# Reordering the front of a decoder trunk with expert retrieval: output projection, second head norm, and one more modulation tile

### Which function is being tuned?

```python
for layer in range(2):
    mod = silu(c) @ ada_w[layer] + ada_b[layer]              # 1024 x 6144
    sh1, sc1, g1, sh2, sc2, g2 = split(mod, 6)
    h = rms_norm(x, norm_mix_g[layer]) * (1 + sc1) + sh1
    if layer == 0:
        q, k, v, u = split(h @ ab_w_in)                      # 4 x 512 columns
        q, k = rms_norm per head (8 heads of 64)
        y = concat(dilated_attention(q, k, v), multiscale_pool(u)) @ ab_w_out
    else:
        y = short_gated_conv(h) @ conv_w_out
    x = x + g1 * y
    h = rms_norm(x, norm_ffn_g[layer]) * (1 + sc2) + sh2
    # PEER: 8 heads, top 16 of 128 x 128 experts; each expert a row of u and of v
    q = h @ peer_w_q; top-16 of each half's scores; top-16 of the 256 sums -> expert, gate g
    act = gelu(einsum('td,thkd->thk', h, u_tab[expert]))
    x = x + g2 * einsum('thk,thkd->td', g * act, v_tab[expert])
```

### Which lines change?

`GAP_TILES` names tile (1, 0), the first modulation tile of the second layer. It leaves the lane that computes it between the gathers; its `modpart` (two 1 MB loads through the weight ring, summed by TensorE) now stands in the front behind the output projection, and its `mod` behind the first half's second norm. The output projection's two `out` stages now stand ahead of `mod` of (0, 9), which follows the new `modpart`. `pool` and `poolout` of the second half come directly behind that; `qknorm` of the second half moves behind the norm and its transposes, and the `qkT` transposes behind the first query and key. The two halves of `modsum` are now chosen by the order of the tiles and no longer by the tile's parity.

```diff
--- before.py
+++ after.py
@@ -54,6 +54,8 @@
 POOL_TILES = [(1, 2), (1, 3), (0, 10), (0, 11)]
 PIECES = 4
 
+GAP_TILES = [(1, 0)]
+
 SHARED = 4
 ROW_PARTS = (2, 5)
 COLUMN_PARTS = {0: 0, 1: 1, 3: 2, 4: 3}
@@ -70,7 +72,7 @@
 
     def mods(layer, parts):
 
-        tiles = [2 * part + half for part in parts for half in range(2)]
+        tiles = [2 * part + half for part in parts for half in range(2) if (layer, 2 * part + half) not in GAP_TILES + POOL_TILES]
         steps = [("modpart", layer, tiles[0])]
         for this, after in zip(tiles, tiles[1:]):
             steps += [("modpart", layer, after), ("mod", layer, this)]
@@ -186,11 +188,12 @@
     order += [("score", 0, 0), ("mod", 0, 5), ("pool", 0), ("score", 0, 1), next(d), ("in", 0, 1), ("probT", 0, 0), next(d)]
     order += [("poolout", 0), ("value", 0, 0), ("mod", 0, 6), ("in", 1, 1), next(d), ("probT", 0, 1), next(d)]
     order += [("value", 0, 1), ("outp", 0, 0), ("mod", 0, 7), ("attout", 0), ("in", 3, 1), next(d), next(d), ("attT", 0)]
-    order += [("mod", 0, 8), next(d), ("outp", 0, 1), next(d), ("mod", 0, 9), ("out", 0, 0), ("qknorm", 1), ("out", 0, 1)]
-    order += [("qkT", 1, 0), ("qkT", 1, 1), ("pool", 1), ("poolout", 1)]
-    order += [("outread", 0, 0), ("outread", 0, 1), ("norm", 0, 1)] + [("mod", *tile) for tile in POOL_TILES[:2]] + normed(0, 1)[1:]
+    order += [("mod", 0, 8), next(d), ("outp", 0, 1), next(d), ("out", 0, 0), ("out", 0, 1)]
+    order += [("modpart", *GAP_TILES[0]), ("mod", 0, 9), ("pool", 1), ("poolout", 1)]
+    order += [("outread", 0, 0), ("outread", 0, 1), ("norm", 0, 1), ("mod", *GAP_TILES[0])] + [("mod", *tile) for tile in POOL_TILES[:2]]
+    order += normed(0, 1)[1:] + [("qknorm", 1)]
     first = routing(0, [0])[:-1]
-    order += queries(0, [0]) + first[:-1] + [("in", 2, 1)] + queries(0, [1]) + first[-1:]
+    order += queries(0, [0]) + [("qkT", 1, 0), ("qkT", 1, 1)] + first[:-1] + [("in", 2, 1)] + queries(0, [1]) + first[-1:]
     order = whole([s for s in order if s[0] not in sum(parts.values(), ())])
     order += replicas(0) + [("mod", *tile) for tile in POOL_TILES[2:]]
     lane([("wg", 0, 0)] + routing(0, [1]), 0, 3)
@@ -207,9 +210,9 @@
         name, *w = stage
         c = w[0] % CHUNKS
         if name == "modpart":
-            return [(S0 if w[1] // 2 == 5 else T0 if w[0] else 2, stage)]
+            return [(S0 if w[1] // 2 == 5 else 0 if tuple(w) in GAP_TILES else T0 if w[0] else 2, stage)]
         if name == "mod":
-            if tuple(w) in POOL_TILES:
+            if tuple(w) in POOL_TILES + GAP_TILES:
                 return [(3, stage)]
             return [(S1 if w[1] // 2 == 5 else T1 if w[0] else 3, stage)]
         if name == "normT":
@@ -377,7 +380,7 @@
         def sums_of(layer, i):
 
             if (layer, i) not in POOL_TILES:
-                return modsum[:, i % 2, :]
+                return modsum[:, summed_tiles.index(("mod", layer, i)) % 2, :]
             return {(1, 2): ring[:, 5, 2 * NT:3 * NT], (1, 3): ring[:, 5, 3 * NT:4 * NT],
                     (0, 10): grow[:, 1, 0:NT], (0, 11): grow[:, 1, NT:D]}[layer, i]
 
@@ -977,7 +980,7 @@
                 before = summed_tiles.index(("mod", layer, i)) - 2
                 if before >= 0:
                     wait_full(act, *summed_tiles[before])
-                nc.scalar.activation(modsum[:, i % 2, :], bank_of("modpart", layer, i)[:, :], ACT.Copy)\
+                nc.scalar.activation(sums_of(layer, i), bank_of("modpart", layer, i)[:, :], ACT.Copy)\
                     .then_inc(free_of("modpart", layer, i), 1)
 
             def mod_(layer, i):
@@ -1189,10 +1192,10 @@
                     k = 4 * half + q
                     scale = silu32[:, k, 31:32]
                     if k == 0:
-                        last = nc.vector.tensor_scalar(modsum[:, i % 2, :], w[:, q, :], scale, None, ALU.mult)
+                        last = nc.vector.tensor_scalar(sums_of(layer, i), w[:, q, :], scale, None, ALU.mult)
                     else:
-                        last = nc.vector.scalar_tensor_tensor(out=modsum[:, i % 2, :], in0=w[:, q, :], scalar=scale,
-                                                              in1=modsum[:, i % 2, :], op0=ALU.mult, op1=ALU.add)
+                        last = nc.vector.scalar_tensor_tensor(out=sums_of(layer, i), in0=w[:, q, :], scalar=scale,
+                                                              in1=sums_of(layer, i), op0=ALU.mult, op1=ALU.add)
                     if q < 3:
                         link(last)
                 last.then_inc(mod_added, 1)
```

### Where does the old version spend its time?

How to read it: one execution, slowest core, us unless ns; L and a number is a source line. 1 busy time by engine, 2 the same in 40 slices (tenths; PEclk the granted TensorE clock), 3 DMA queues, 4 the chain that set the end, 5 groups by cost and what they waited for, 6 DMA issues and landing times.

```text
span 1679.9 us, 19525 instructions
## 1 busy us (share of the span) xinstructions
PE 1158.4 (69%) x6632; PEld 482.7 (29%) x6632; DVE 1086.1 (65%) x2444; ACT 470.7 (28%) x1495; POOL 696.4 (41%) x624
## 2 busy tenths in 40 slices
PE   5986787767675667677656688766676665556665
PEld 2444442223222224343213266322222211101100
DVE  2675566755565585766686664766566777777744
ACT  1312352322232232222233221232233322323221
POOL 0897334533433343334343322334344444444441
PEclk8997778777777777778878789877777767677666
DMA  9965899999999999999999999999999999999995
GB/s 377 353 238 200 324 337 413 421 421 422 420 421 421 421 421 420 421 421 418 421 421 421 420 412 420 418 421 421 419 421 419 413 422 419 416 421 421 421 417 228
DMA packets 94007, 667.85 MB, mean 398 GB/s; under 512 B 10556, under 2 KB 11068, under 8 KB 14036
## 3 DMA queue, kind: packets, MB, share of 16 engines
q0 software_dynamic: 76032, 545.29, 78.7%
q1 hardware_dynamic: 17876, 121.32, 18.1%
HBM read 665.52 MB, written 1.05 MB: 397 GB/s over the span
## 4 chain that ended last, share of the span: by engine, by line
DMA 46%; PE 26%; DVE 16%; issue 5%; ACT 5%; POOL 1%; ACTq 0%; DVEq 0%; SPq 0%; POOLq 0%
DMA t_ring<-in_uv,t_ids 42%; DVE t_ring L1374 6%; PE p_t L887 5%; PE p_a L942 4%; PE p_b L942 3%; PE p_a L869 3%; PE p_b L869 2%; DMA t_wring<-in_ada 2%; PE p_a L753 1%; DMA t_wring<-in_w_conv 1%; DVE t_modsum L1194 1%; ACT t_wt L1132 1%; DMA t_wring<-in_w_out 1%; ACT L1126 1%; PE p_b L850 1%
## 5 line engine op out<-in xcount | busy, mean ns | idle before, releaser
L606 POOL DMA_INDIRECT t_ring<-in_uv,t_ids x512 | 556.3, 1087 | 898.5 <-PE p_a L942 465.7
L1374 DVE CUSTOM_DVE_ANT_0 t_ring<-t_ring,t_hrep 128x1024 f32<-128x1024 f32 x512 | 636.1, 1257 | 424.0 <-DMA t_ring<-in_uv,t_ids 304.0
L942 PE MATMUL p_b<-t_ring,t_wt 128*32 128x512 f32 x1024 | 339.7, 832 | 243.6 <-ACT t_wt L1132 242.1
L942 PE MATMUL p_a<-t_ring,t_wt 128*32 128x512 f32 x1024 | 309.8, 791 | 209.0 <-ACT t_wt L1132 208.1
L1126 ACT ACTIVATE t_gel<-t_dots 128x1 f32<-128x1 f32 x512 | 103.1, 201 | 742.0 <-DVE t_dots L1374 740.8
L1132 ACT ACTIVATE t_wt<-t_wg,t_gel 128x32 f32<-128x32 f32 x512 | 164.5, 321 | 149.3 <-PE p_a L942 73.7
L942 PEld LDWEIGHTS p_b<-t_ring,t_wt 128*32 128x32 f32 x1024 | 42.2, 125 | 484.1 <-ACT t_wt L1132 480.4
L942 PEld LDWEIGHTS p_a<-t_ring,t_wt 128*32 128x32 f32 x1024 | 39.9, 122 | 387.6 <-ACT t_wt L1132 375.0
L887 PE MATMUL p_t<-t_hT,t_wring 128*128 128x128 f32 (+1 forms) x768 | 126.3, 326 | 5.6 <-ACT t_hT L1009 4.3
L887 PEld LDWEIGHTS p_t<-t_hT,t_wring 128*128 128x128 f32 x768 | 113.1, 202 | 34.4 <-issue 22.9
L1126 ACT ACT_TABLE_LOAD x35 | 44.9, 1283 | 52.7 <-DVE t_dots L1374 52.5
(11 more groups left out here) (180 smaller groups left out, 1117.1 us busy)
## 6 DMA issues: line engine op xcount, KB each, us to landing
t_wring<-in_ada SPq DMA_DIRECT2D x40, 1024.0 KB, 9.9
t_wring<-in_w_q SPq DMA_DIRECT2D x24, 1024.0 KB, 10.8
t_wring<-in_w_conv SPq DMA_DIRECT2D x24, 1024.0 KB, 11.1
t_wring<-in_w_out SPq DMA_DIRECT2D x16, 1024.0 KB, 9.8
t_ring<-in_ada POOLq DMA_DIRECT2D x16, 512.0 KB, 5.8
t_ring<-in_uv,t_ids POOLq DMA_INDIRECT x512, 18.4
t_hrep<-in_w_in SPq DMA_DIRECT2D x4, 1024.0 KB, 13.0
t_ring<-in_w_in SPq DMA_DIRECT2D x4, 1024.0 KB, 25.3
```

The lines of the kernel that those rows point to most:

```text
L606: nc.gpsimd.indirect_dma_start(out=ring[:, u % RING, :], out_offset=None, in_=a[f"uv{v // CHUNKS}"], in_offset=bass.IndirectOffsetOnAxis(a ...
L942: last = nc.tensor.matmul(bank[BLK * b:BLK * b + BLK, :], wt[:, n % 2, s, :], ring[:, u % RING, D + half * NT:D + (half + 1) * NT], start= ...
L1374: last = nc.vector.tensor_tensor_reduce(out=ring[:, u % RING, 0:D], in0=ring[:, u % RING, 0:D], in1=hrep[:, v % CHUNKS, u % QUAD, :], scal ...
```

### What were the times without the change?

| | before |
|---|---|
| median of 3 runs | 1671.49 us (1671.42 to 1678.04) |
| the profiled execution: its own time | 1681.86 us |
| its span | 1679.9 us |
| TensorE / vector / scalar / GpSimd busy | 69% / 65% / 28% / 41% of the span |
| HBM read | 665.52 MB, 397 GB/s over the span |
| DMA packets of the indirect queue | 545.29 MB, 78.7% of the 16 engines' span |
| the chain that ended last | DMA 46%, TensorE 26%, vector 16%, issue 5%, scalar 5% |
| first indirect gather issued | at 177.10 us |

### Did it help?

New time over old: 1.0055, so slower.

| | before | after |
|---|---|---|
| median | 1672.59 us (5 runs, 1671.42 to 1678.04) | 1682.95 us (5 runs, 1678.88 to 1688.70) |
| ratio | | 1.0055, 95% interval 1.0028 to 1.0082 |
| the profiled execution, own time / span | 1681.86 / 1679.9 us | 1678.88 / 1676.9 us |
| first indirect gather issued | 177.10 us | 181.88 us |

What follows compares the result with a forecast made beforehand. From the first row gather on, DMA was taken as the bound, at 421 GB/s. First gather later, +8.5 us, less 5.0 us for moved bytes, gave +3.5 us: 1675 us, range 1667 to 1682.

Steps and rivals of the forecast that it cites:

- the sum: Whole kernel: first gather +8.5 us, bytes leaving the gathers -5.0 us, together +3.5 us.
- The gathers give back what the tile's bytes cost: DMA-bound gather phase: moving two 1 MB loads (2.1 MB) out at 421 GB/s takes off 5.0 us.
- The new tile's second load holds up the front: Front: second load waits for a ring slot until near 139, lands near 146; projection reads begin near 149, not 141.8.
- The idle DMA that the prediction counted on: Last 40 us of the front: DMA mostly idle; the 5.0 us gain holds provided the front doesn't grow.
- The normed and transposed activations (hT) 7 us later: Front: later reads, plus first read (1.4) and one more column round trip (1.4), put hT near 164, 7 us later.
- The head norm hidden, two transposes added: Before the first gather: head norm (6.6 us) vanishes under the query's matmuls; two q/k transposes (1.04 us and a copy) precede the relay.
- The rival: Front: second load lands about when projection ends, front 4 us shorter, 1662.5 us; faster by over 0.5% had chance 0.12.
- More than 0.5% slower: Whole kernel: outcome slower by over 0.5%, chance 0.11; within 0.5% had 0.77.

### Why was the prediction right about the direction and the sum, and what it left short?

The main cause. The change makes the kernel slower by 0.55% (interval 0.28 to 0.82; again 0.37%, 0.14 to 0.59), because it puts a modulation tile, whose sum has to wait for a weight load, into the one stretch of the front (all work ahead of the first gather) where TensorE and the vector engine work in order behind each other, and this costs more than the saturated gathers get back. The front from attention's last value products, up to which the kernels are alike, to the first gather took 72.4 and 71.2 us before and 81.4 and 79.7 us with the change, 8.8 us more on average; with the same new order but the tile left between the gathers, where it was, it took 71.9 us. So in the traces the tile is the cause and the order is not. The timed ratios alone do not part the two: the new order without the tile measured 1.0022 (1.0001 to 1.0042) where the change, on the same chip, measured 1.0037; on another chip the same order with the tile at the very end of the front measured 0.9998 (0.9983 to 1.0012). The gathers, from the first one's issue to the end, took 1502.8 and 1503.1 us before and 1495.0 and 1500.7 with it, 5.1 us less on average.

- **The gathers give back what the tile's bytes cost: right.** The prediction said 2.1 MB / 421 GB/s = 5.0 us, since that stage is saturated throughout. With the tile's loads and sum left out altogether the stretch from the middle of the first visit to the last dot product was 5.0 us shorter than with the tile in its place between the gathers (1283.5 and 1288.5 us). With the change it was 7.7 to 9.4 us shorter (1279.3 and 1279.0, beside 1286.9 to 1288.5), of which 5.0 are bytes; the first 64 gathers lost 1.2 and 6.3 us of it again (206.1 and 211.1 us beside 204.9, the mean of before). What the other 3 or 4 us are stays open, and that both traces together give 5.1 us, as forecast, is in part chance.

- **The new tile's second load holds up the front: right.** It was said to be issued when the projection's first output tile frees its slot and to land near 146 us, with the projection's reads near 149. In the trace the slot was freed at 133.64 us and the data were there at 140.34, TensorE having waited 2.32 us for it, and the reads began at 143.12. Counted in the times of the trace before (4.24 us later), that is 144.6 and 147.4. The load took 6.68 us; while TensorE waited for it, DMA was busy throughout (share 0.99, 406 GB/s). The idle DMA that the prediction counted on came only later: before, the last 40 us of the front had a share of 0.41, but 0.71 in 141 to 144 us and 0.74 in 144 to 150; with the change nothing was moved in 151 to 160 us. The Trainium skill, "DMA: Bandwidth & Descriptors", section "Anatomy of one DMA", gives a transfer a constant part of about 2.0 us beside its bytes; for 1 MB that is an estimate of 4.4 us by its 436 GB/s, and the trace has 6.68 us here, with the tile's first half and the modulation pieces of GpSimd on the same engines.

- **The normed and transposed activations (hT) 7 us later: right in kind, and to the microsecond by luck.** Forecast 164 us, measured 159.92 + 4.24 = 164.2. The reads began 1.6 us earlier than forecast (147.4 and not 149), and from there to hT it took 1.6 us longer (16.8 us and not the 12.4 + 1.4 + 1.4 = 15.2 of the forecast). From the projection's end to hT it took 22.9 us where it had taken 12.5 us. Of these 10.3 us, 5.9 are the later start of the reads; 2.4 are the first read and its addition, which used to hide under the second output tile (1.4 forecast); 2.1 are the columns behind the norm (1.4 forecast). On the other side the projection began 1.8 us earlier from the common event (1.5 to 2 forecast), and it lasted 8.8 us and not 10.1, its first tile 5.37 us and not 6.71. That second gain was not in the sum; it nearly makes up for the two parts that came out longer.

- **The clock, which the sum left out.** In the 9 us before hT TensorE was granted 0.50 of its clock, the lower level of 1.2 GHz; before, it was granted 0.79 in 150 to 157 us. The last two groups of eight matmuls for a tile's columns took 1.84 us each, and such a group 0.95 and 1.02 us before; the first query's 32 matmuls took 6.61 us (5.74 us in the second trace of the change), and 5.63 and 5.96 us before. Most of this belongs to the new order and not to the tile: with the order alone, in a front as short as before, the last group came behind 3.67 us of idleness and took 1.84 us too, and the query took 6.16 us. The tile adds one more slow group, 0.8 to 0.9 us of the front's 9. "TensorE: Matmul & The Clock Gate" of the Trainium skill, Part 1, calls the throttled state the default which activity releases; the trace agrees: before, TensorE stood idle for 8.15 us, then the projection's first tile took 6.71 us (granted 0.53 in 132.6 to 141 us) and its second 3.60 us (granted 1.00 in 141 to 144 us).

- **The head norm hidden, two transposes added: right.** The second half's head norm ran from 156.88 to 164.27 us, beside the making of hT and the first query's matmuls (160.01 to 166.62). From hT to the first gather it was 22.0 us and not 20.1, of which 1.0 us is the slower query and 0.9 us the q/k transposes; 1.4 us were forecast. In the second traces it was 21.1 and 20.5 us.

- **The rival, that the load lands as the projection ends and the order then shortens the front by 4 us: not so.** The load landed 3.3 us behind the projection's end (137.06 us). With the order alone the projection did end 3.5 to 4.1 us earlier, but the first gather came no earlier than before (71.9 us behind the common event, and 72.0 and 74.8 us in two more kernels with this order and the tile elsewhere, beside 72.4 and 71.2): from the projection's end to hT it took 14.8 us (12.5 and 11.6 before), and from hT to the first gather 21.5 us (20.1 and 20.5 before). And an early landing would not have been enough. With tile 9's columns ahead of the new tile, so that no read waited for the load, the front was still 78.6 us: TensorE itself stood 1.8 us at the load, did 2.1 us of the tile's matmuls and one more group of columns, and pooling, columns and transposes came behind it. Only with the tile's matmuls at the very end of the front, behind the copies of h for the dot products, was the front back at 72.0 us. Then the vector engine stood at the tile's columns ahead of the first dot product, which came 8.5 us later behind the first gather than before (16.0 and 7.5 us); that kernel measured 0.9998 (0.9983 to 1.0012), so nothing was won.

- **The total came out short.** Forecast +3.5 us; the stretches of the traces say 8.8 - 5.1 = +3.7 us; the timed ratios say +9.2 and +6.2 us. 3.7 us lies inside the second interval (2.3 to 9.9 us) and 1 us under the first (4.7 to 13.7 us). The median, 1682.95 us, is 1 us above the range of 1667 to 1682; 1.0055 times the median then known, 1671.49, is 1680.7. More than 0.5% slower, 8.4 us, was given a chance of 0.11; one of the two comparisons came out there (1.0055) and one did not (1.0037). Where the difference of some 3 to 5 us between the traces' sum and the timed ratio comes from stays open. The order alone shows one of the same sign (timed +3.7 us, by the traces 0), so it may belong to the new order; against that stand the kernel with the same order and the tile at the end of the front (timed -0.3 us, by the traces +1.0) and the one with the tile left out (timed -1.5, by the traces -1.0). A second timing of the unchanged kernel differs by 1.5 us as well, and the stretch ahead of the common event, the same in all kernels, took from 94.2 to 105.3 us in the eight traces.

### What carries over to other kernels?

Taking bytes out of a saturated stage was worth bytes over bandwidth here (5.0 us for 2.1 MB at 421 GB/s), and no more than that is safely counted; ask then what the engines that work in order will stand at in the place where the work goes. DMA that is idle over a stretch on average does not make a load there free: through a ring of three slots it starts only when an earlier user is done (here at 133.66 us, with DMA busy, and not in the idle 9 us from 151 us on), and every engine that executes the stage stands at it, TensorE at the weights, the vector engine at the columns. Moving the stage past one engine's critical reads passes the wait to the next engine; look at all of them, up to the first use behind it, before placing it.

### What did the hardware show that was not expected?

- Short groups of matmuls between waits ran at the lower clock level (granted 0.50, 1.2 GHz), and moving work away from between them brought that about here. With the new order and the tile elsewhere TensorE stood idle for 3.67, 4.28 and 4.70 us in three kernels ahead of the last group of eight column matmuls before hT, and the group took 1.84, 1.83 and 1.84 us; in the two traces of the kernel before it stood idle for 1.57 and 0.54 us and the group took 1.02 us. Two such slow groups stand ahead of hT with the change. The norm's eight transposes behind it took 1.95 us, and 1.09 us in the second trace of before. The pooling's 16 matmuls took 2.02 to 2.03 us in the kernels without the tile ahead of them and 3.38 to 3.48 us right behind the wait for the tile's load.
- Equal code wanders by more than such a change: 94.2 to 105.3 us for the untouched first part in eight traces, and 5.1 us in the first 64 gathers of two traces of one kernel. The saturated stage, from dot 64 on, repeats within 0.3 us with the change and within 1.3 us before.
